# The last two tiles' final norm in halves on two engine paths, and the last v output on POOL

## The diff under test

For tiles 14 and 15 (`LAST`) the last norm is computed in halves of 512 columns. ScalarE squares and sums columns 0 to 511 as soon as the first half of `out` is added (`fsh`), and columns 512 to 1023 after the second (`fsq`); VectorE adds both sums in `rf`. After the power, ScalarE and POOL scale columns 0 to 511 (`fsc`, `yg`), and VectorE scales columns 512 to 1023 by both factors in one instruction (`yh`); each half is stored for itself. Tile 15's `vout` moves from VectorE to POOL, where it stands behind `mixB(15)`. The lists of TensorE, ScalarE, VectorE, POOL and SyncE are reordered for tiles 12 to 15.

```diff
--- before.py
+++ after.py
@@ -26,6 +26,7 @@
 NR = NMT_P
 SI = NTILE_P
 SQ = 5
+LAST = (NTILE_P - 2, NTILE_P - 1)
 TILES = [[2 * r, 2 * r + 1] for r in range(NR)]
 
 
@@ -161,6 +162,7 @@
         ssx = sbn(2, "ssx", [128, 1])
         rsx = sbn(2, "rsx", [128, 1])
         ssf = sbn(2, "ssf", [128, 1])
+        ssh = sbn(2, "ssh", [128, 1])
         rsf = sbn(2, "rsf", [128, 1])
         idb = sb("idb", [128, 128], BF16)
         idf = sb("idf", [128, 128])
@@ -236,8 +238,8 @@
 
         t_sc, v_sTm, t_kT, v_KhT, v_Spb, t_o, t_u, v_S = (sem(n) for n in ("t_sc", "v_sTm", "t_kT", "v_KhT", "v_Spb", "t_o", "t_u", "v_S"))
         a_osq, v_rso, g_rso, v_on, t_m, v_t1, g_P, g_mixB = (sem(n) for n in ("a_osq", "v_rso", "g_rso", "v_on", "t_m", "v_t1", "g_P", "g_mixB"))
-        t_onT, v_mixA, t_out, v_res, a_fsq, v_rsf, g_rsf, a_fsc, g_y = (sem(n) for n in (
-            "t_onT", "v_mixA", "t_out", "v_res", "a_fsq", "v_rsf", "g_rsf", "a_fsc", "g_y"))
+        t_onT, v_mixA, t_out, v_res, a_fsq, v_rsf, g_rsf, a_fsc, g_y, a_fsh, v_yh, g_vout = (sem(n) for n in (
+            "t_onT", "v_mixA", "t_out", "v_res", "a_fsq", "v_rsf", "g_rsf", "a_fsc", "g_y", "a_fsh", "v_yh", "g_vout"))
 
         t_scS, v_sTmS, t_kTS, v_KhTS, a_s0b, v_KhTm, t_q, a_oq, t_uq, v_snew, t_oT = (sem(n) for n in (
             "t_scS", "v_sTmS", "t_kTS", "v_KhTS", "a_s0b", "v_KhTm", "t_q", "a_oq", "t_uq", "v_snew", "t_oT"))
@@ -499,9 +501,9 @@
                 o_turn(r), mix(s), F(r, 0), scores(a), F(r, 1), scores(b), o_u(a), state(r, 0), ZA(r, 0), onT(s), Q(r, 0), out(s, 0), out(s, 1)
                 Q(r, 1), mix(a), state(r, 1), onT(a), o_u(b), ZA(r, 1), ZB(r, 0), mix(b), out(a, 0), out(a, 1), ZB(r, 1), state(r, 2), onT(b)
                 U(r, 0), xT(n0), U(r, 1), state(r, 3), out(b, 0), V(c), V(d), out(b, 1), I(c), xT(n1), I(d)
-            scores(12), F(7, 0), o_u(12), F(7, 1), Q(7, 0), scores(13), Q(7, 1), mix(12), onT(12), mix(13), o_u(13), I(14), out(12, 0), out(12, 1)
-            I(15), V(14), onT(13), V(15), out(13, 0), out(13, 1), U(7, 0), U(7, 1), scores(14), ZB(7, 0), o_u(14), scores(15), ZA(7, 0), mix(14)
-            ZB(7, 1), o_u(15), ZA(7, 1), onT(14), mix(15), out(14, 0), onT(15), out(14, 1), out(15, 0), out(15, 1)
+            scores(12), F(7, 0), o_u(12), F(7, 1), Q(7, 0), scores(13), mix(12), Q(7, 1), onT(12), I(14), o_u(13), mix(13), out(12, 0), out(12, 1)
+            V(14), onT(13), I(15), V(15), out(13, 0), U(7, 0), out(13, 1), U(7, 1), scores(14), ZB(7, 0), o_u(14), scores(15), ZA(7, 0), ZB(7, 1)
+            mix(14), onT(14), o_u(15), ZA(7, 1), mix(15), out(14, 0), onT(15), out(14, 1), out(15, 0), out(15, 1)
 
         def scalar(e):
             w = Waits(e)
@@ -677,14 +679,26 @@
                 w.wait_ge(t_out, 2 * y + 2)
                 if y >= 2:
                     w.wait_ge(v_rsf, y - 1)
-                e.activation(mixT[y % 2][:].rearrange("p c t -> p (c t)"), xres[y % 3][:], AF.Square, accum_out=ssf[y % 2][:]).then_inc(a_fsq, 1)
+                scratch = mixT[y % 2][:].rearrange("p c t -> p (c t)")
+                if i in LAST:
+                    e.activation(scratch[:, 512:1024], xres[y % 3][:, 512:1024], AF.Square, accum_out=ssf[y % 2][:]).then_inc(a_fsq, 1)
+                else:
+                    e.activation(scratch, xres[y % 3][:], AF.Square, accum_out=ssf[y % 2][:]).then_inc(a_fsq, 1)
+
+            def fsh(i):
+
+                y = yo(i)
+                w.wait_ge(v_res, 2 * y + 1)
+                w.wait_ge(t_out, 2 * y + 1)
+                e.activation(on[y % 2][:], xres[y % 3][:, 0:512], AF.Square, accum_out=ssh[y % 2][:]).then_inc(a_fsh, 1)
 
             def fsc(i):
                 if i is None:
                     return
                 y = yo(i)
                 w.wait_ge(g_rsf, y + 1)
-                e.activation(xres[y % 3][:], xres[y % 3][:], AF.Copy, scale=rsf[y % 2][:]).then_inc(a_fsc, 1)
+                o = xres[y % 3][:, 0:512] if i in LAST else xres[y % 3][:]
+                e.activation(o, o, AF.Copy, scale=rsf[y % 2][:]).then_inc(a_fsc, 1)
 
             def spatial_bias():
                 w.wait_ge(t_cP, 1)
@@ -708,8 +722,9 @@
                 osq(s), fsq(z), F(r, 0), fsc(z), s0c(r, 0), s0c(r, 1), F(r, 1), osq(a), oq(r, 0), ln(r), ZA(r, 0), fsq(s), Q(r, 0), Q(r, 1)
                 s0c(r, 2), fsc(s), xsq(n0), oq(r, 1), osq(b), s0c(r, 3), ZB(r, 0), ZA(r, 1), exps(r), ZB(r, 1), oq(r, 2), fsq(a), U(r, 0), U(r, 1)
                 fsc(a), oq(r, 3), xsq(n1), gvv(c), gvv(d), vh(c), vh(d)
-            fsq(11), fsc(11), F(7, 0), F(7, 1), osq(12), Q(7, 0), Q(7, 1), ln(7), osq(13), exps(7), gvv(14), gvv(15), fsq(12), vh(14), fsc(12)
-            fsq(13), vh(15), U(7, 0), U(7, 1), osq(14), fsc(13), ZB(7, 0), ZB(7, 1), ZA(7, 0), osq(15), ZA(7, 1), fsq(14), fsc(14), fsq(15), fsc(15)
+            fsq(11), fsc(11), F(7, 0), F(7, 1), osq(12), Q(7, 0), ln(7), Q(7, 1), osq(13), exps(7), gvv(14), fsq(12), gvv(15), fsc(12), U(7, 0)
+            vh(14), fsq(13), U(7, 1), vh(15), osq(14), fsc(13), ZB(7, 0), ZB(7, 1), ZA(7, 0), osq(15), ZA(7, 1), fsh(14), fsq(14), fsc(14), fsh(15)
+            fsq(15), fsc(15)
 
         def vector(e):
             w = Waits(e)
@@ -825,14 +840,13 @@
                 e.scalar_tensor_tensor(vrs[x % 2][:, 1:2], mv[x % 2][:, 0:1], -1.0, vrs[x % 2][:, 0:1], ALU.mult, ALU.mult).then_inc(v_vrs, 1)
 
             def vout(i):
-                if i not in (SI, NTILE_P - 1):
-                    return
-                k = 1 if i == SI else 2
+                if i != SI:
+                    return
                 t = gv[xo(i) % 2]
-                w.wait_ge(a_vout, k)
+                w.wait_ge(a_vout, 1)
                 w.wait_ge(d_const, 64)
                 e.tensor_tensor(t[:], t[:], g_bc[:], ALU.mult).then_inc(v_vout, 1)
-                w.wait_ge(v_vout, 2 * k - 1)
+                w.wait_ge(v_vout, 1)
                 e.tensor_tensor(t[:], t[:], b_bc[:], ALU.add).then_inc(v_vout, 1)
 
             def I(i):
@@ -954,6 +968,14 @@
                 o = xres[y % 3][:, 512 * hf:512 * hf + 512]
                 e.tensor_tensor(o, banks[bank_of[("out", i, hf)]][:], o, ALU.add).then_inc(v_res, 1)
 
+            def yh(i):
+
+                y = yo(i)
+                w.wait_ge(g_rsf, y + 1)
+                w.wait_ge(d_const, 64)
+                o = xres[y % 3][:, 512:1024]
+                e.scalar_tensor_tensor(o, o, rsf[y % 2][:], gf_bc[:, 512:1024], ALU.mult, ALU.mult).then_inc(v_yh, 1)
+
             def rf(i):
                 if i is None:
                     return
@@ -961,6 +983,10 @@
                 w.wait_ge(a_fsq, y + 1)
                 if y >= 2:
                     w.wait_ge(a_fsc, y - 1)
+                if i in LAST:
+                    w.wait_ge(a_fsh, i - LAST[0] + 1)
+                    e.tensor_tensor(ssf[y % 2][:], ssf[y % 2][:], ssh[y % 2][:], ALU.add).then_inc(v_yh, 1)
+                    w.wait_ge(v_yh, 2 * (i - LAST[0]) + 1)
                 e.tensor_scalar(rsf[y % 2][:], ssf[y % 2][:], 1.0 / D, EPS, ALU.mult, ALU.add).then_inc(v_rsf, 1)
 
             bounds(), cast(0, 0), xT(0), cast(0, 1), xT(1), xT(SI), cast(1, 0), cast(1, 1), kks(0), kksS(), spatial(), scan(0), cast(2, 0)
@@ -976,10 +1002,10 @@
                 add(s, 1), snew(r, 0), spb(b), rf(s), t1f(a), mixA(a), snew(r, 1), khm(r, 2), scan(r), rs(b), E(r), onn(b), add(a, 0), t1f(b)
                 add(a, 1), snew(r, 2), mixA(b), xT(n0), rf(a), khm(r, 3), snew(r, 3), add(b, 0), upd(b), bn(c), bn(d), vr(c), add(b, 1), xT(n1)
                 I(c), vr(d), I(d)
-            spb(12), sc(12), rf(11), upd(12), kks(7), rs(12), sc(13), onn(12), t1f(12), spb(13), mixA(12), scan(7), rs(13), t1f(13), E(7), onn(13)
-            I(14), upd(13), add(12, 0), add(12, 1), mixA(13), spb(14), I(15), bn(14), rf(12), bn(15), vr(14), add(13, 0), add(13, 1), vr(15), sc(14)
-            rf(13), vout(15), sc(15), rs(14), upd(14), spb(15), onn(14), t1f(14), upd(15), rs(15), mixA(14), onn(15), t1f(15), add(14, 0), mixA(15)
-            add(14, 1), rf(14), add(15, 0), add(15, 1), rf(15)
+            spb(12), sc(12), rf(11), upd(12), kks(7), sc(13), rs(12), spb(13), onn(12), t1f(12), mixA(12), scan(7), I(14), t1f(13), rs(13), E(7)
+            onn(13), add(12, 0), add(12, 1), mixA(13), upd(13), bn(14), I(15), spb(14), rf(12), vr(14), bn(15), add(13, 0), add(13, 1), vr(15)
+            rf(13), sc(14), sc(15), rs(14), upd(14), onn(14), spb(15), t1f(14), upd(15), rs(15), mixA(14), onn(15), t1f(15), add(14, 0), mixA(15)
+            add(14, 1), rf(14), add(15, 0), add(15, 1), yh(14), rf(15), yh(15)
 
         def gpsimd(e):
             w = Waits(e)
@@ -1088,7 +1114,18 @@
                 y = yo(i)
                 w.wait_ge(a_fsc, y + 1)
                 w.wait_ge(d_const, 64)
-                e.tensor_tensor(xres[y % 3][:], xres[y % 3][:], gf_bc[:], ALU.mult).then_inc(g_y, 1)
+                n = 512 if i in LAST else D
```

(33 more changed lines are left out.)

## The computation

```python
# one mixer layer, then a final RMS norm
h = rms_norm(x, norm_g)
q, f, i, z_a, u, v, z_b = split(h @ w_in)          # 7 groups of 512 columns
o_a, s_new = hgrn2_chunked(silu(q), log(forget(f)), 1 - forget(f), i, s0)
o_a = rms_norm(o_a, hgrn_norm_g) * silu(z_a)
v_n = layer_norm(gelu(v), sgu_ln_g, sgu_ln_b)      # the last chunk's v_n is an output
o_b = gelu(u) * spatial_mix(v_n, w_s, b_s) * silu(z_b)
out = x + concat(o_a, o_b) @ w_out
y = rms_norm(out, final_norm_g)                    # output, 1024 columns a row
```

## Where the time went without the edit

| | before |
|---|---|
| measured runs, us | 406.29, 409.77, 433.13 |
| profiled execution, us | 404.59 |
| its span on the slowest core, us | 402.7 |
| spans of the eight cores, us | 397.5 to 402.7 |
| busy: PE, DVE, ACT, POOL | 84%, 65%, 66%, 52% |

### One profiled run, no edit

One profiled execution on the slowest core, in us unless ns is written; L12 is line 12 of the kernel. 1 busy time (PEld: TensorE's weight loads), 2 busy tenths in 40 slices (PEclk: granted clock), 3 DMA queues, 4 the chain that ended last, 5 costly groups with the idle time before them and its releaser, 6 DMA issues.

```text
span 402.7 us, 9036 instructions; the slowest of 8 cores (397.5 to 402.7 us)
## 1 busy us (share of the span) xinstructions
PE 337.2 (84%) x2824; PEld 239.4 (59%) x2824; DVE 263.6 (65%) x631; ACT 266.2 (66%) x523; POOL 209.9 (52%) x183
## 2 busy tenths in 40 slices
PE   0189979586989889998999899999999999899570
PEld 0167767254864676567656765767658756548430
DVE  0338304585866788578857786878667956896860
ACT  2439498745883699559855986477848874857522
POOL 2220052432566347744685368617991886485725
PEclk9998698896999999999999999999999999999996
DMA  7989999953351636251535143600351302200513
GB/s 197 321 283 261 283 297 296 259 198 113 125 180 30 210 107 184 63 227 55 158 116 199 54 132 106 208 2 33 128 166 45 107 30 77 106 1 2 162 74 130
DMA packets 36913, 57.61 MB, mean 143 GB/s; under 512 B 2946, under 2 KB 20226, under 8 KB 36868
## 3 DMA queue, kind: packets, MB, share of 16 engines
q1 hardware_dynamic: 36868, 57.05, 44.7%
HBM read 43.15 MB, written 13.89 MB: 142 GB/s over the span
## 4 chain that ended last, share of the span: by engine, by line
PE 44%; DVE 17%; issue 13%; ACT 12%; POOL 6%; DMA 5%; POOLq 1%; DVEq 1%; ACTq 0%; SPq 0%
PE bank L308 20%; PE bank L330 9%; PE bank L453 7%; DVE bb L781 3%; DMA sza<-w_in 2%; ACT mixT L680 2%; DMA s0buf<-s 2%; ACT Tt L544 2%; POOL rso L1076 2%; DVE xres L955 1%; DVE vrs L825 1%; DVE mixT L945 1%; DVE t L929 1%; DVE stat L812 1%; PE bank L281 1%
## 5 line engine op out<-in xcount | busy, mean ns | idle before, releaser
L308 PE MATMUL bank<-hT,w_in_sb 128*128 128x256 bf16 x1280 | 155.2, 279 | 7.4 <-ACT Tt L536 3.0
L308 PEld LDWEIGHTS bank<-hT,w_in_sb 128*128 128x128 bf16 x1280 | 126.1, 100 | 27.9 <-issue 9.2
L330 PE MATMUL bank<-w_in_sb,hT 128*128 128x512 bf16 x272 | 64.2, 385 | 5.3 <-DVE w_in_sb L742 4.1
L453 PE MATMUL bank<-w_out_sb,mixT 128*128 128x512 bf16 x272 | 62.8, 379 | 2.3 <-DVE mixT L945 1.9
L1076 POOL TENSOR_TENSOR rso<-rso,mhalf 128x4 f32<-128x4 f32 x17 | 20.8, 1223 | 59.7 <-DVE rso L909 59.7
L330 PEld LDWEIGHTS bank<-w_in_sb,hT 128*128 128x128 bf16 x272 | 26.2, 99 | 36.7 <-issue 8.4
L1091 POOL TENSOR_TENSOR xres<-xres,gf_bc 128x1024 f32<-128x1024 f32 x17 | 44.0, 2586 | 3.2 <-ACT xres L687 3.2
L453 PEld LDWEIGHTS bank<-w_out_sb,mixT 128*128 128x128 bf16 x272 | 25.8, 98 | 32.1 <-issue 3.7
L635 ACT ACTIVATE vhat<-gv,vrs 128x512 bf16<-128x512 f32 x16 | 13.0, 811 | 33.6 <-DVE vrs L825 33.6
L1110 POOL TENSOR_TENSOR mixT<-t,gu 128x512 bf16<-128x512 bf16 x16 | 19.5, 1219 | 22.5 <-DVE t L929 22.1
L955 DVE TENSOR_TENSOR xres<-bank,xres 128x512 f32<-128x512 f32 x34 | 23.1, 687 | 11.1 <-PE bank L453 11.1
(11 more groups left out here) (157 smaller groups left out, 677.4 us busy)
## 6 DMA issues: line engine op xcount, KB each, us to landing
xin<-xp SPq DMA_DIRECT2D x16, 512.0 KB, 6.4
xres<-xp SPq DMA_DIRECT2D x16, 512.0 KB, 4.7
yp<-xres SPq DMA_DIRECT2D x16, 512.0 KB, 3.2
xres<-w_in SPq DMA_DIRECT2D x20, 256.0 KB, 7.4
s0buf<-s SPq DMA_DIRECT2D x16, 256.0 KB, 3.0
ss_o<-s0buf SPq DMA_DIRECT2D x16, 256.0 KB, 2.5
mixT<-w_in SPq DMA_DIRECT2D x8, 256.0 KB, 8.6
s0buf<-w_in SPq DMA_DIRECT2D x5, 256.0 KB, 8.8
```

The costliest lines, as they stand in the source:

```text
L308: mm = e.matmul(banks[bk][:, bl * 256:(bl + 1) * 256], w_in_sb[:, c, col:col + 128], hT[r % 2][:, c, :], start=(c == 0), stop=(c == 7))
L330: mm = e.matmul(banks[bk][:], src[:, c, :], w_in_sb[:, c, 512 * g:512 * g + 512], start=(c == 0), stop=(c == 7))
L453: mm = e.matmul(banks[bk][:], mixT[yo(i) % 2][:, c, :], w_out_sb[:, c, 512 * hf:512 * hf + 512], start=(c == 0), stop=(c == 7))
```

## A guess before measuring

The prediction took two chains between engines at the end, with TensorE idle or done, as what matters: 2.7 us at the tail and about 2 at tile 14, 4.7 off 409.8, giving 405; it put down 404.8 us, range 400.5 to 408.8.

## Timing with the edit

Change in run time: -1.3%.

The changed kernel takes 400.95 us (median of 20 runs, lowest 399.75), the kernel before 406.66 us (median of 20 runs, the first three among them). The ratio is 0.9869, 95% interval 0.9849 to 0.9890: 5.3 us faster, between 4.5 and 6.1 by the interval. In some executions of either kernel one die runs at a lower clock and the time is some per cent longer (415.40 us here, 433.13 before): the ratios and their intervals leave those out, the medians do not. The profiled execution took 402.76 us.

What follows compares the result with a forecast made beforehand.

Steps and rivals of the forecast that it cites:

- The base: Time of the kernel before from which the forecast subtracted its savings: 409.8 us.
- the sum of 4.7 us: Total saving forecast from the end of the kernel and the stretch at tile 14: 4.7 us, 1.2%.
- The tail: Chain behind the last residual add, 6.9 us to the store's issue: store issued about 2.7 us earlier.
- squares: Behind the last add: only half of the squares remains, 0.8 us for 1.25, counted as 0.4 saved.
- the two sums: Behind the last add: one tiny extra add comes in, costing 0.2 us.
- POOL's wait: Before the last power, which waited for POOL's full-width multiply of tile 14: POOL free in time, 0.8 us saved.
- the scale: After the last power: the scale is halved, 0.55 us saved.
- POOL's gain multiply: Before the last store: halved from 2.34 to about 1.2 us, counted as 1.15 saved.
- VectorE freed at tile 14: At 370 us, v output gone from VectorE: masking, tile 14's norm and tile 15's outputs move up about 2 us.
- The v output on POOL counted as free: Moved v output costs POOL about 2.5 us, in a gap between last gate and tile 14's power; nothing counted.
- The reordering counted as 0 plus or minus 1.5 us: New order of tiles 12 to 15 in the lists: counted as 0 plus or minus 1.5 us.
- The way to the other side: Moved v output on POOL slows VectorE, reordered lists bring waits around tiles 12 and 13: both gains lost, 411 us.

## Review

### Why the direction and the mechanism held, and the number did not

The main cause of the 5.3 us is two separate shortenings on the path that ends the kernel, of nearly equal size in the traces. The v output of tile 15 no longer stands ahead of the masking of tile 15's scores on VectorE: moved to POOL alone it brings tile 15's output matmuls from 9.53 to 7.33 us behind tile 14's on every core, and the kernel from 406.2 to 403.7 us (ratio 0.9930, 2.8 us). The last norm's halves bring the last add's distance to the end of the span from 10.2 us to 7.6 to 8.0: done alone, the ratio is 0.9961, 1.6 us with an interval from 0.1 to 3.1. With both and the old order of the lists the kernel takes 400.8 us, as the changed kernel does (400.95), and on its two cores at full clock it is 58.7 us from the first output matmul of tile 12 to the end, 4.8 under the 63.5 of before: the parts add; the reordering brings 0.24 us in the traces and nothing that the timed runs show.

- **The base: the step that failed.** The forecast took 4.7 us off 409.8 us, the median of the first three runs. That gives 405.1; the 404.8 us put down lies 0.3 us lower, with no term for it. Over 20 runs the kernel before takes 406.66 us, 3.1 us less than the base, and that is most of the 3.9 us by which 404.8 missed 400.95. The profiled execution, 404.59 us, and the lowest run, 406.29 us, both lay below the median used and spoke against it. Set against 406.66, 404.8 is a fall of only 1.9 us where 5.3 was measured; the sum of 4.7 us stood nearer to it. The time lies inside the range (400.5 to 408.8), near its lower edge.
- **The tail: 2.7 us forecast, 2.3 measured to the last issue.** Link by link, forecast and measured: squares 0.4 and 0.43 saved, the two sums 0.2 and 0.36 added, POOL's wait 0.8 and 0.70, the scale 0.55 and 0.43, POOL's gain multiply 1.15 and 1.08. The mechanism was right. The sums cost more since VectorE's new half of tile 14 (1.35 us beside a POOL multiply, 0.75 us without one) stands ahead of them in its list, up to 1.68 us on cores whose clock fell, where the whole stretch takes up to 4.9 us; small instructions did not halve with their width (ScalarE 1.15 to 0.72 us). The landing of the last store gave up to 0.3 us more on one core (3.05 us, against 3.3) and took 0.6 on another (3.9).
- **VectorE freed at tile 14: about 2 us forecast, 2.2 measured** with the v output moved alone. That POOL's gain multiplies would hold the rest back was right too: they still stretch VectorE's state copy, 0.69 us where no POOL multiply is running when it starts, to 2.14 us. The Trainium skill, page "SBUF — State Buffer", section "SBUF: two separate sides", says that VectorE and GpSimd share one pair of SBUF ports, and that a VectorE instruction with two SBUF inputs and a GpSimd one that reads SBUF block each other there, whichever starts first holding the pair for its whole length. The trace agrees: 2.89 us for the copy that started with POOL's multiply of 2.35 us, and, in the changed kernel, 0.69 us for the norm of tile 14 beside that multiply, one of whose inputs comes from PSUM.
- **The v output on POOL counted as free: right.** Its two instructions (1.27 us each) lie at 385.1 to 387.8 us on the slowest core, and the power of tile 14 is due at 390.46.
- **The reordering counted as 0 plus or minus 1.5 us: measured 0.24 us gained.** It makes tile 13's outputs 1.24 us later and tile 14's 0.47, and wins 0.7 back between tiles 14 and 15.
- **A term was missing: TensorE's clock.** From the first output matmul of tile 12 to the end of the span it is 63.5 us in the kernel before and, on the two cores of the changed kernel at full clock, 58.6: 4.9 us less, close to the sum of 4.7. On the other six the granted clock fell to 1.2 GHz within 0.9 us of the start of tile 14's first projection, behind gaps of 1.2 and about 2 us, and the projections took 8.8 to 9.2 us in place of 7.65. The change is not needed for it: with the norm's halves alone, where TensorE has exactly the list of before, four of eight cores lost 1.4 us to it, and with the v output alone on POOL seven of eight lost 1.3 to 1.7. In the profiled execution of the kernel before no core did. So its trace against the six late cores gives only 2.9 us (63.5 minus their median of 60.6), and the timed 5.3 us suggests that ordinary runs of the kernel before lose it as well. Their clocks point the same way: in 14 of 25 timed runs the slowest core had a mean granted clock of 0.955 or 0.956 of full speed, and their median is 406.6 us; in the other 11 it was 0.960 or more, and their median is 404.9; the profiled execution, with 0.961, is like these. Where in the kernel the clock fell in those runs is not on record.
- **The way to the other side** (moved POOL work slowing VectorE, and new waits at tiles 12 and 13, 411 us) did not come about: the new waits came, 0.47 us by tile 14, and cost nothing by tile 15; and beside the moved v output VectorE's four gate multiplies, which read a PSUM bank, kept their 1.12 us.

### What to carry to other kernels

At the end of a kernel, count the chain behind the last matmul link by link: a row-wise norm can start its sum on the first half, and two engines can each finish one half, and each link saves less than half of itself. Look in an engine's fixed list for output work that nothing else needs and that stands ahead of work others wait for; 3.4 us of it on VectorE was worth 2.2 us of the kernel. Take the base of a forecast from many runs, or from the profiled run beside the lowest ones, when three runs spread by more than the gain you expect.

### What the runs showed of the hardware that was not expected

TensorE's clock fell without any long idle stretch. In the changed kernel TensorE waited 1.2 us, worked 2.8 us from tile 15's outputs on, waited 2 us more, and then, on six cores, ran six or seven 512-column matmuls at 0.43 us each in place of 0.22. Cores of one execution with the same list and the same gaps differ: two stayed at 2.4 GHz, six did not. So do executions: with one list, that of before, no core lost the clock in one and four of eight in another. With thirteen matmuls in the gaps whose result nobody reads, all eight stayed at 2.4 GHz in the one execution traced, and nothing was delayed: tile 15's outputs stayed at 37.6 us. The Trainium skill, page "TensorE: Matmul & The Clock Gate", section "What's actually happening", says that the array's default is the halved clock and that activity releases it, on a schedule that does not follow the kernel. Both findings agree with it: cores with equal work differ (six of eight against two), and with filler work none of eight fell.

A POOL multiply stretched VectorE instructions with two SBUF operands, each time by less than the multiply still had to run: 0.69 us became 2.89, 2.14 and 1.71 us for the state copy at different tiles, and 0.75 became 1.35 us for the scaled half.
